# The combinations of u in DRAM: seven pieces of 2 KB per partition in place of one row of 14 KB

## The chip, the core and the metric

The kernel runs on one core of one Trainium2 chip. The metric is device time in microseconds of one execution: the time before is the median of 3 runs. A change is given as the difference to it. In the profile, PE is TensorE, DVE is VectorE, ACT is ScalarE, POOL is GpSimd and SP is SyncE; "ACTq" is an instruction of ACT's queue that issues a DMA. q1 is the DMA queue that SP fills, q10 the one that ACT fills, q0 the one that POOL fills. All three are served by the same 16 DMA engines.

## The reference, cut to what matters

One residual block on a sequence of 512 positions of width 2048. The attention half ends in x. What the change touches is the feed-forward half, DFF = 5632:

```python
h2 = rms_norm(x, norm2_w[l]) * (1.0 + scale2) + shift2
g, u = jnp.split(h2 @ w_ffn_in[l], 2, axis=-1)
x = x + gate2 * ((jax.nn.silu(g) * u) @ w_ffn_out[l])
```

In the kernel "u" stands for the whole product silu(g) * u, a matrix of 512 positions by 5632.

## The kernel before, in words

**Number format and products.** Every operand of a product is split into a high and a low fp32r part, and each product is three matmuls (high by high, high by low, low by high). In the feed-forward half, matrices are multiplied in blocks of 256 by a scheme of 7 products in place of 8 (`BLOCKS = 7`): each operand is turned into 7 combinations of its blocks. A combination is 256 columns wide (`HB`), so the 7 of them are `CW` = 1792 columns, and high and low together are 2 * CW = 3584 columns of 4 bytes: 14 KB per partition, 1792 KB for 128 partitions.

**Units.** The feed-forward half is a table `UNITS` of 264 units, worked through in order by four engines. A unit is 7 products by 2 halves by 3 matmuls, 42 matmuls of 256 columns (lines 827 to 830). The first 176 units are part 1 (w_ffn_in): 22 groups g of 8 units, and each group yields 256 columns of u. The last 88 units are part 2 (w_ffn_out), in three chunks of u (8, 8 and 6 groups of u each, `CHUNKS`). In a chunk, 4 output groups n are worked through, each over all units of the chunk, and every group is accumulated into y.

**The weights.** For each unit SP loads 512 KB of raw weights into one of 4 ring slots `w_raw` (line 548 in part 1, two loads of 256 KB in runs of 1 KB; line 551 in part 2, one load of 512 KB in runs of 2 KB). It may load unit v when `lo_p` and `sums_done` show that unit v - 4 has been read. DVE forms sums of the raw blocks (`sum_first`, line 1415, and lines 1422 and 1427), ACT rounds to the high part (`high_p`, line 1038, and `high_s`, line 1042) and DVE subtracts for the low part (`low_p`, line 1432, and `low_s`, line 1437). The result is one of three `w_slot`. In its step w, DVE first waits for the raw weights of unit w + 3, and only then forms the low part of unit w + 2. PE waits for `lo_p` and `lo_s` of its unit.

**The way of u.** After a group of part 1, DVE and ACT put the 7 combinations of u, high and low, into `u_stage` (lines 1108 and 1532). POOL stores them into the DRAM tensor `u_fm[g]` (line 1742), and signals `u_stored`. ACT must have `u_stored` of the group before when it writes `u_stage` again (`u_high`), a whole group of 8 units later. At the end of part 1, and again in the last output group of the first and second chunk, `mov`, which holds the combinations that all products stream, is replaced: as soon as PE has finished with slice s of the old contents, ACT issues the load of slice s of the next chunk (`load_mov`, line 1119). There are 22 such loads in three transitions of 8, 8 and 6. PE needs slice s again 8 units after it gave it up:

```python
                act.wait_ge(e_unit, v + 1)
                act.wait_ge(u_stored, 16 * (p0 + CHUNKS[nxt]))
                act.dma_start(mov[:, s * 2 * CW:(s + 1) * 2 * CW].bitcast(F32), u_fm[p0 + s]).then_inc(mov_landed[s], 16)
```

ACT's step w of part 1 and 2 is: `high_p(w + 2)`, `high_s(w + 2)`, `load_mov(w - 1)`, then what a group's end needs. So an issue of a load of mov that takes long holds back the weights' high parts behind it.

**y.** Part 2 accumulates in `y_grp`, which POOL loads from `y_fm` (line 1737) and stores back (line 1749) at 1 MB a time, in 2 KB runs, once per output group.

Of the kernel before, what the change touches and what calls it, by code (L numbers as in the profile page):

```python
# [7 lines left out]
P = 128  # L8
ALU = mybir.AluOpType
ACT = mybir.ActivationFunctionType  # L10
F32 = mybir.dt.float32
# [3 lines left out]
S = 512  # L15
# [54 lines left out]
BLOCKS = 7  # L70
CW = BLOCKS * HB
PAIRS = KD // 2
FG = DFF // HB
# [46 lines left out]
def build_block(nc, x, c, w_ada, b_ada, norm1_w, w_in, b_forget, swa_q_norm_w, swa_k_norm_w,  # L120
                swa_sinks, fox_q_norm_w, fox_k_norm_w, w_o_swa, w_o_fox, w_out, norm2_w,
                w_ffn_in, w_ffn_out, consts, out):
    with ExitStack() as ctx:
        def sem(name):
            return ctx.enter_context(nc.semaphore(name))
# [6 lines left out]
        def at(name, offset, cols, dt=F32):  # L132
            assert offset + 4 * cols <= arena_bytes, (name, offset, cols)
            return nc.alloc_sbuf_tensor_at(name, [P, cols], dt, offset=arena_base + offset)
# [38 lines left out]
        mov = at("mov", H, PAIRS * 2 * CW, F32R)  # L173
        blocks_of = [at("blocks0", STORE + 24 * T, 8 * HB), at("blocks1", STORE + 28 * T, 8 * HB)]
        ht = at("ht", STORE + 32 * T, 2 * S)
        u_stage = at("u_stage", STORE + 28 * T, 2 * CW, F32R)
# [12 lines left out]
        for name, cols in (("ident", P), ("ones", P), ("mod", 6 * KD), ("bada", 6 * KD), ("vec", 64),  # L189
# [43 lines left out]
        x_fm = nc.dram_tensor("x_fm", [KD, P, S], F32).ap()  # L233
        gate_fm = nc.dram_tensor("gate_fm", [2 * KD, P, S], F32).ap()
        y_fm = nc.dram_tensor("y_fm", [KD, P, S], F32).ap()
        u_fm = nc.dram_tensor("u_fm", [FG, P, 2 * CW], F32).ap()


        raw_landed = [sem(f"raw_landed{s}") for s in range(RING)]
# [40 lines left out]
        sg_done, u_mul, u_comb, u_hi_done, u_ready, u_stored = (  # L280
            sem("sg_done"), sem("u_mul"), sem("u_comb"), sem("u_hi_done"), sem("u_ready"), sem("u_stored"))
        mov_landed = [sem(f"mov_landed{n}") for n in range(PAIRS)]
# [102 lines left out]
        def ends(v):  # L385

            return UNITS[v][1] if 0 <= v < NV and UNITS[v][2] == UNITS[v][3] - 1 else None
# [458 lines left out]
        def _(act):  # L846
# [45 lines left out]
            with act.Fori(0, G_N // 4) as i:  # L892
                for q in range(4):
                    p = 4 * i + q
# [215 lines left out]
            def load_mov(v):  # L1110

                part, g, s, steps, p, ch, n = UNITS[v]
                nxt = 0 if part == 1 else ch + 1
                if nxt == len(CHUNKS) or s >= CHUNKS[nxt] or (g != FG - 1 if part == 1 else n != OG - 1):
                    return
                p0 = sum(CHUNKS[:nxt])
                act.wait_ge(e_unit, v + 1)
                act.wait_ge(u_stored, 16 * (p0 + CHUNKS[nxt]))
                act.dma_start(mov[:, s * 2 * CW:(s + 1) * 2 * CW].bitcast(F32), u_fm[p0 + s]).then_inc(mov_landed[s], 16)

            def copy_out(m, bk):
                n, tb = divmod(m, TB)
# [10 lines left out]
            for w in range(NV):  # L1133
                if w + 1 < PAIRS:
                    h2_high(w + 1)
                if w + 2 < PAIRS:
                    h2_block(w + 2)
                if w + 2 < NV:
                    high_p(w + 2)
                    high_s(w + 2)  # L1140
                if w >= 1:
                    load_mov(w - 1)
                if ends(w) is not None:
                    evict(ends(w))
                g = ends(w - 1)
                if g is not None and g < FG:
                    silu(g)
                g = ends(w - 3)
                if g is not None and g < FG:
                    u_high(g)  # L1150
                part, g, s, steps, p, ch, n = UNITS[w]
                if w >= 1 and ch == len(CHUNKS) - 1:
                    pn, ps = UNITS[w - 1][6], UNITS[w - 1][2]
                    if UNITS[w - 1][5] == ch and pn > 0 and ps >= 2:
                        copy_out((pn - 1) * TB + ps - 2, 7)
# [439 lines left out]
        def _(pool):  # L1595
            g = nc.gpsimd
# [56 lines left out]
            with pool.Fori(0, A_I) as i:  # L1653
                s = ADA_A + 2 * i
# [72 lines left out]
            def load_y(k):  # L1727

                n = k % OG
                if k == 0:  # L1730
                    pool.wait_ge(y_spilled, 16 * PAIRS)
                    pool.wait_ge(u_stored, 16 * FG)
                elif k >= 2 and k - 2 < OG * (len(CHUNKS) - 1):
                    pool.wait_ge(y_stored[k % 2], 16 * (k // 2))
                elif k >= 2:
                    pool.wait_ge(o_turned, TB * (k - 2 - OG * (len(CHUNKS) - 1) + 1))
                pool.dma_start(y_grp[k % 2][:].rearrange("p (k s) -> p k s", k=4),
                               y_fm[4 * n:4 * n + 4].rearrange("k p s -> p k s")).then_inc(y_landed[k % 2], 16)

            for g in range(FG):  # L1740
                pool.wait_ge(u_ready, g + 1)
                pool.dma_start(u_fm[g], u_stage[:].bitcast(F32)).then_inc(u_stored, 16)  # L1742
            load_y(0)
            load_y(1)
            for k in range(OG * len(CHUNKS)):
                n = k % OG
# [30 lines left out]
```

## Time and profile before

| what | value |
|---|---|
| median of 3 runs | 2795.8 us (2795.72 to 2797.96) |
| the profiled execution, its own time | 2794.91 us |
| its span | 2793.3 us |
| PE busy | 2641.8 us, 95% |
| DVE, ACT, POOL busy | 2045.2, 1040.1, 346.4 us |
| mean granted clock of TensorE | 0.978 of full speed |
| DMA over the span | 487.55 MB, 175 GB/s |
| q1, q10, q0 | 354.10, 44.57, 86.91 MB |
| part 1 (w_ffn_in) begins and ends | about 1338 and 2300 us |

How to read it: the span is the profile's own measure and leaves out 1.6 us of the execution's time. The shares are means over stages of very different kinds: attention until 1330 us, the feed-forward half after that. In the feed-forward half PE is busy nearly all the time but for three short stretches, which begin near 2300, 2470 and 2640 us. A granted clock of 1.00 is TensorE's 2.4 GHz level and 0.5 its 1.2 GHz level, and values between are means over a stretch.

### The profile page before, as it was taken

The page shows a single profiled execution, that of the slowest core. Times are in us where ns is not written, and L with a number is a line of the kernel's source. Part 1 is how long each engine was busy: PE and PEld are TensorE (multiplying, and loading weights), DVE is VectorE, ACT ScalarE, POOL GpSimd, SP SyncE. Part 2 cuts the span into 40 slices and gives each one's busy share as a digit, 9 for nine tenths or more (in the row PEclk, how much of TensorE's full clock was granted, in tenths as well). Part 3 has the DMA queues.
Part 4 walks back from the last instruction along what each step waited for, and adds up shares of the span by engine and source line. Part 5 has one row for each costly group of instructions (what it writes and reads, how often), then busy time and mean ns, then how long its engine had stood idle before and what let it go on. Part 6 is the DMA issues. An engine that isn't in the chain of part 4 may idle for free.

```text
span 2793.3 us, 45382 instructions
## 1 busy us (share of the span) xinstructions
PE 2641.8 (95%) x17052; PEld 2410.8 (86%) x17052; DVE 2045.2 (73%) x3235; ACT 1040.1 (37%) x1377; POOL 346.4 (12%) x340
## 2 busy tenths in 40 slices
PE   4689999999999999999679999999999999999998
PEld 3567888878888888888579999999999999989998
DVE  7978887843333367755678888888888879878696
ACT  4233333333333322222344444444444434333343
POOL 2633322210000011223000000000000000000000
PEclk9799999999999999999889999999999999999999
DMA  9876666533333277777314444444454477494743
GB/s 318 261 221 192 171 177 180 165 96 98 93 102 98 83 225 225 248 229 233 102 59 160 145 139 159 159 141 150 152 163 129 159 282 253 148 358 149 287 151 120
DMA packets 385415, 487.55 MB, mean 175 GB/s; under 512 B 17028, under 2 KB 338840, under 8 KB 379128
## 3 DMA queue, kind: packets, MB, share of 16 engines
q1 hardware_dynamic: 364344, 354.10, 40.8%
q0 software_dynamic: 15648, 86.91, 9.0%
q10 hardware_dynamic: 5280, 44.57, 4.0%
q8 instruction: 98, 1.61, 0.2%
q14 instruction: 45, 0.37, 0.0%
HBM read 415.78 MB, written 69.73 MB: 174 GB/s over the span
## 4 chain that ended last, share of the span: by engine, by line
PE 83%; DVE 6%; DMA 3%; issue 3%; ACT 2%; POOL 2%; SPq 0%; POOLq 0%; DVEq 0%; ACTq 0%
PE bank L827 14%; PE bank L830 14%; PE bank L829 14%; PE bank L579 12%; PE bank L581 12%; PE bank L580 12%; DMA w_raw<-in_w_ffn_out 3%; PE bank L710 1%; DVE w_slot L1432 1%; DVE ada_acc L1203 1%; DVE w_slot L1437 1%; POOL ada_sum L1612 1%; PE bank L590 1%; DVE mov L1499 1%; PE bank L731 1%
## 5 line engine op out<-in xcount | busy, mean ns | idle before, releaser
L827 PE MATMUL bank<-mov,w_slot 128*128 128x256 f32 x3696 | 1057.7, 286 | 63.4 <-DVE mov L1499 27.5
L829 PE MATMUL bank<-mov,w_slot 128*128 128x256 f32 x3696 | 1054.3, 285 | 0.0
L830 PE MATMUL bank<-mov,w_slot 128*128 128x256 f32 x3696 | 1053.9, 285 | 0.0
L827 PEld LDWEIGHTS bank<-mov,w_slot 128*128 128x128 f32 x3696 | 718.4, 194 | 67.4 <-issue 34.3
L829 PEld LDWEIGHTS bank<-mov,w_slot 128*128 128x128 f32 x3696 | 718.4, 194 | 0.0
L830 PEld LDWEIGHTS bank<-mov,w_slot 128*128 128x128 f32 x3696 | 718.2, 194 | 0.0
L1178 DVE TENSOR_TENSOR w_lo<-w_raw,w_hi 128x1024 fp32r<-128x1024 f32 (+1 forms) x196 | 244.7, 1249 | 387.6 <-ACT w_hi L863 387.1
L579 PE MATMUL bank<-h_hi,w_hi 128*128 128x512 f32 x1296 | 515.3, 398 | 0.0
L581 PE MATMUL bank<-h_hi,w_lo 128*128 128x512 f32 x1296 | 505.5, 390 | 0.0
L580 PE MATMUL bank<-h_lo,w_hi 128*128 128x512 f32 x1296 | 504.6, 389 | 0.0
L1038 ACT ACTIVATE w_slot<-w_raw 128x768 fp32r<-128x768 f32 x264 | 223.1, 845 | 581.9 <-PE bank L830 546.6
L863 ACT ACTIVATE w_hi<-w_raw 128x1024 fp32r<-128x1024 f32 (+1 forms) x196 | 205.8, 1050 | 548.1 <-PE bank L581 448.7
L1432 DVE TENSOR_TENSOR w_slot<-w_raw,w_slot 128x768 fp32r<-128x768 f32 x264 | 252.1, 955 | 185.9 <-ACT w_slot L1038 185.9
L1203 DVE SCALAR_TENSOR_TENSOR ada_acc<-w_raw,small_all,ada_acc 128x256 f32<-128x256 f32 x560 | 313.6, 621 | 14.5 <-DMA w_raw<-in_w_ada 14.4
L1437 DVE TENSOR_TENSOR w_slot<-w_sum,w_slot 128x1024 fp32r<-128x1024 f32 x264 | 321.9, 1219 | 1.1 <-ACT w_slot L1042 1.1
L1042 ACT ACTIVATE w_slot<-w_sum 128x1024 fp32r<-128x1024 f32 x264 | 276.2, 1046 | 51.9 <-DVE w_sum L1427 51.9
L579 PEld LDWEIGHTS bank<-h_hi,w_hi 128*128 128x128 f32 x1296 | 243.5, 188 | 52.0 <-issue 2.4
L581 PEld LDWEIGHTS bank<-h_hi,w_lo 128*128 128x128 f32 x1296 | 243.2, 188 | 52.2
L580 PEld LDWEIGHTS bank<-h_lo,w_hi 128*128 128x128 f32 x1296 | 243.6, 188 | 51.0 <-issue 1.9
L1415 DVE TENSOR_TENSOR w_sum<-w_raw 128x512 f32<-128x512 f32 x264 | 182.1, 690 | 50.3 <-DMA w_raw<-in_w_ffn_out 48.1
L1742 POOL DMA_DIRECT2D u_fm<-u_stage x22 | 11.8, 537 | 966.3 <-DVE u_stage L1532 966.3
L1422 DVE TENSOR_TENSOR w_sum<-w_sum,w_raw 128x256 f32<-128x256 f32 x264 | 111.4, 422 | 0.1
(203 smaller groups left out, 2452.5 us busy)
## 6 DMA issues: line engine op xcount, KB each, us to landing
w_raw<-in_w_ffn_in SPq DMA_DIRECT2D x352, 256.0 KB, 3.1
w_raw<-in_w_ada SPq DMA_DIRECT2D x160, 512.0 KB
w_raw<-in_w_ffn_out SPq DMA_DIRECT2D x88, 512.0 KB, 4.5
u_fm<-u_stage POOLq DMA_DIRECT2D x22, 1792.0 KB, 7.1
mov<-u_fm ACTq DMA_DIRECT2D x22, 1792.0 KB, 10.8
w_raw<-in_w_in SPq DMA_DIRECT2D x132, 256.0 KB
w_raw<-in_w_in SPq DMA_DIRECT2D x64, 512.0 KB
shift_raw<-in_w_ada SPq DMA_DIRECT2D x32, 512.0 KB, 8.0
```

The costliest lines, as they stand in the source:

```text
L579: nc.tensor.matmul(bank[b][:], lhsT=whi[:, cols], rhs=xh, start=first_k, stop=False)
L580: nc.tensor.matmul(bank[b][:], lhsT=whi[:, cols], rhs=xl, start=False, stop=False)
L581: mm = nc.tensor.matmul(bank[b][:], lhsT=wlo[:, cols], rhs=xh, start=False, stop=last_k)
L827: nc.tensor.matmul(dst, lhsT=wh, rhs=xh, start=s == 0 and t == 0, stop=False, skip_group_check=True)
L829: nc.tensor.matmul(dst, lhsT=wh, rhs=xl, start=False, stop=False, skip_group_check=True)
L830: mm = nc.tensor.matmul(dst, lhsT=wl, rhs=xh, start=False, stop=last, skip_group_check=True)
L1038: nc.scalar.activation(blk(slot_hi(v), 0, 3), blk(e_raw_slot(v), 1, 3), ACT.Copy).then_inc(hi_p, 1)
L1042: nc.scalar.activation(blk(slot_hi(v), 3, 4), sums(v)[:], ACT.Copy).then_inc(hi_s, 1)
L1178: v.tensor_tensor(lo, raw, hi.bitcast(F32), ALU.subtract).then_inc(lo_done, 1)
L1203: v.scalar_tensor_tensor(out=acc, in0=wk, scalar=ck, in1=acc, op0=ALU.mult, op1=ALU.add).then_inc(ada_mac, 1)
L1432: nc.vector.tensor_tensor(blk(slot_lo(v), 0, 3), blk(e_raw_slot(v), 1, 3), blk(slot_hi(v), 0, 3).bitcast(F32), ALU.subtract).then_inc(lo_p, 1)
L1437: nc.vector.tensor_tensor(blk(slot_lo(v), 3, 4), sums(v)[:], blk(slot_hi(v), 3, 4).bitcast(F32), ALU.subtract).then_inc(lo_s, 1)
```

## The change

`u_fm` gets another shape: [22, 7, 128, 512] in place of [22, 128, 3584]. One piece of 512 numbers (2 KB) of every partition lies in 256 KB in a row, and the 7 pieces of a partition lie 256 KB apart. The contents of `mov` and `u_stage` in SBUF stay as they are. The store and the load are told of it by their access patterns, so each now names 7 pieces of 2 KB per partition, 896 pieces in place of 128. Both still begin with the 128 partitions as the outermost dimension. No engine has an instruction more or less, and none is at another place.

```diff
-        u_fm = nc.dram_tensor("u_fm", [FG, P, 2 * CW], F32).ap()
+        u_fm = nc.dram_tensor("u_fm", [FG, BLOCKS, P, S], F32).ap()
...
-                act.dma_start(mov[:, s * 2 * CW:(s + 1) * 2 * CW].bitcast(F32), u_fm[p0 + s]).then_inc(mov_landed[s], 16)
+                act.dma_start(mov[:, s * 2 * CW:(s + 1) * 2 * CW].bitcast(F32).rearrange("p (b n) -> p b n", b=BLOCKS),
+                              u_fm[p0 + s].rearrange("b p n -> p b n")).then_inc(mov_landed[s], 16)
...
-                pool.dma_start(u_fm[g], u_stage[:].bitcast(F32)).then_inc(u_stored, 16)
+                pool.dma_start(u_fm[g].rearrange("b p n -> p b n"),
+                               u_stage[:].bitcast(F32).rearrange("p (b n) -> p b n", b=BLOCKS)).then_inc(u_stored, 16)
```

## Rows read from the trace of the kernel before

**Rows 1.** The page's part 1: busy time, share of the span and instructions.

```profile
PE 2641.8 (95%) x17052; PEld 2410.8 (86%) x17052; DVE 2045.2 (73%) x3235; ACT 1040.1 (37%) x1377; POOL 346.4 (12%) x340
```

**Rows 2.** Waits of DVE and ACT, 1550 us to the end: total, times, longest.

```profile
POOL u_fm L1742 <- DVE u_stage L1532: 806.4, 20, 50.5
ACT w_slot L1038 <- PE bank L830: 505.0, 204, 4.4
...
DVE w_sum L1415 <- DMA w_raw<-in_w_ffn_out: 48.1, 9, 8.6
...
ACT w_slot L1038 <- DMA w_raw<-in_w_ffn_out: 35.3, 8, 7.5
```

**Rows 3.** Stretches of 20 us, an undisturbed one first: busy us, PEclk, DMA.

```profile
core 0: us, PE busy (x) PEld busy (x) DVE busy (x) ACT busy (x) POOL busy (x), PEclk, DMA share, GB/s
2380.00:2400.00 20.00, 20.00 (x169) 20.00 (x168) 16.32 (x25) 8.10 (x11) 0.00 (x0) 1.00 0.25 81
2300.00:2320.00 20.00, 11.72 (x75) 11.26 (x74) 14.94 (x24) 6.95 (x10) 0.00 (x0) 0.74 0.98 380
2470.00:2490.00 20.00, 13.42 (x89) 12.96 (x89) 15.58 (x24) 6.69 (x9) 0.00 (x0) 0.83 1.02 400
2640.00:2660.00 20.00, 13.62 (x90) 13.00 (x90) 14.51 (x23) 6.57 (x8) 0.00 (x0) 0.83 0.81 315
```

**Rows 4.** The chain that ended last, in order of time: start, us, what.

```profile
2286.13 22.27 DMA w_raw<-in_w_ffn_out
...
2452.19 25.57 DMA w_raw<-in_w_ffn_out
...
2623.09 25.74 DMA w_raw<-in_w_ffn_out
```

**Rows 5.** Line 1119, the loads of mov: issue ns, then landing.

```profile
L1119 ACTq DMA_DIRECT2D mov<-u_fm x22: 326/327/351, 2268.5 to 2646.3; - x22
...
DMA to landing us min/median/max: 7.6/10.8/14.8
```

**Rows 6.** Line 551, the weight loads of E2: issue ns, then landing.

```profile
L551 SPq DMA_DIRECT2D w_raw<-in_w_ffn_out x88: 367/368/368, 2275.0 to 2746.0; - x88
...
DMA to landing us min/median/max: 3.4/4.5/25.7
```

**Rows 7.** DMA queues, 2463 to 2466 us: packets, MB, share of 16 engines.

```profile
q10 hardware_dynamic: 76, 1.08, 84.8%
q1 hardware_dynamic: 77, 0.16, 13.3%
```

**Rows 8.** The same, 2293 to 2297 us, a store of u on its way.

```profile
q0 software_dynamic: 63, 0.90, 52.7%
q10 hardware_dynamic: 63, 0.67, 39.5%
q1 hardware_dynamic: 64, 0.13, 8.4%
```

**Rows 9.** The same, 2265 to 2332 us, all of the first transition.

```profile
q10 hardware_dynamic: 1152, 14.68, 53.9%
```

**Rows 10.** The same, 2441 to 2500 us, the second transition.

```profile
DMA packets 4282, 22.24 MB, mean 377 GB/s; under 512 B 304, under 2 KB 304, under 8 KB 3254
...
q10 hardware_dynamic: 1152, 14.68, 62.6%
```

**Rows 11.** The same, 160.5 to 176 us: x_fm in 2 KB pieces.

```profile
q10 hardware_dynamic: 2112, 4.19, 75.2%
```

**Rows 12.** Line 920, the stores of x_fm on the same queue.

```profile
L920 ACTq DMA_DIRECT2D x_fm<-x_raw x4: 438/839/1374, 160.6 to 162.8; - x4
```

**Rows 13.** Line 439, loads queued behind many others at the start.

```profile
L439 SPq DMA_DIRECT2D shift_raw<-in_w_ada x32: 368/373/6577, 8.7 to 138.2; - x32
```

**Rows 14.** Lines 1742 and 1737 of POOL: stores of u, loads of y_grp.

```profile
L1742 POOL DMA_DIRECT2D u_fm<-u_stage x22: 534/534/570, 1477.8 to 2336.0; - x22
...
L1737 POOL DMA_DIRECT2D y_grp<-y_fm x12: 751/751/768, 2344.3 to 2750.3; - x12
```

## The prediction

> **What bounds the kernel now.** I read the shares first: PE is busy 95% of the span [rows 1], so only a stretch where PE waits or runs at a lower clock can give anything back, and only more of such stretches can cost. The table of waits comes next. In the feed-forward half POOL waits 806 us for its next piece of u, ACT waits 505 us for PE in 204 places, 2.5 us each [rows 2]: both are ahead of PE. One other entry isn't slack: DVE waits 48.1 us for raw weights of w_ffn_out, in 9 places, up to 8.6 us, and ACT 35.3 us for the same [rows 2]. The stretches show what that does to PE [rows 3]. In an undisturbed 20 us PE has 169 matmuls at clock 1.00, with DMA at 0.25. In the three transitions, where `mov` is replaced, it has 75, 89 and 90, at mean clocks of 0.74, 0.83 and 0.83 (full is 2.4 GHz), and DMA is at 0.98, 1.02 and 0.81. The chain names the cause in each of the three: 22.3, 25.6 and 25.7 us are the landing of a single 512 KB load of weights [rows 4]. Such a load takes 4.5 us in the median and 25.7 us at worst [rows 6].
>
> **Why the weights land so late.** In 3 us of the second transition q10 (loads of `mov`) moved 76 packets and q1 (weights) 77, but 1.08 MB against 0.16 MB [rows 7]. While a store of u is also on its way, the three queues have 63, 63 and 64 packets [rows 8]. So each engine serves the queues in turn, one packet each, whatever its size. A packet of q10 is a whole row of 14 KB: 0.848 x 3 us x 16 engines / 76 = 0.54 us. One of q1 is 2 KB: 0.133 x 48 / 77 = 0.083 us. A round of the two takes 0.62 us and gives the weights 16 x 2 KB, which is 53 GB/s. PE wants 0.524 MB for each unit of 42 x 0.12 us = 5.04 us (169 matmuls in 20 us, two of them only overlapping an edge), which is 104 GB/s. The weights get half of what they need, for as long as `mov` is loaded. The ring of 4 slots covers the first units, then everything stops: the idle time sits at the end of each transition, as it should by this account.
>
> **The change, part by part.**
> 1. *The loads of mov, 22 of them, in pieces of 2 KB.* A round becomes 0.083 us for the weights and 0.091 us for `mov`. The latter is from the stores of x_fm, the only transfers on q10 in 2 KB pieces now: 0.752 x 15.5 us x 16 / 2048 pieces [rows 11] (64 of its packets are completions). A round of 0.174 us lets the weights have up to 188 GB/s. They need 104, so they are no longer late. While POOL's queue is active too, with packets of one to two pieces, a round is 0.26 to 0.34 us and the weights can have 126 to 96 GB/s; the ring covers so small a deficit for the 10 to 15 us that it lasts.
>    What comes back: (169 - 75) + (169 - 89) + (169 - 90) = 253 matmuls [rows 3], x 0.12 us = 30.4 us. This counts idle time and the lower clock that follows it together. If the weights are never late there is nothing that lowers the clock, since in the undisturbed stretch it is 1.00.
> 2. *What is late next: mov itself.* Seven pieces cost 7 x 0.091 = 0.637 us against 0.564 us for a row of 14 KB (0.539 x 67 us x 16 / 1024 rows, the other 128 packets being completions [rows 9]), 13% more. Beside weights at 104 GB/s, `mov` gets some 260 GB/s, or 7.0 us per load, while ACT issues one each 5.04 us. The second transition now moves 22.24 MB in 59 us [rows 10]; 8 loads x 128 rows x 0.073 us / 16 engines add 4.7 us, so it ends some 64 us after the first issue. PE needs the last slice 15 units or 75.6 us after that issue. Cover: 11 us. The first slice lands in under 15 us (14.8 at most now [rows 5]) and is needed after 40. Cost: 0. If that cover went, PE would wait for `mov_landed` at the first units of a chunk.
> 3. *The issue on ACT.* It takes 0.33 us for 128 rows [rows 5]. For 512 pieces line 920 shows 0.44 to 1.37 us [rows 12]. In proportion, 896 pieces cost between 0.55 us (0.33 + 2 x 0.11) and 2.4 us (1.37 x 896 / 512). ACT waits 2.5 us per unit for PE [rows 2], so both ends are covered, the upper one barely. I take 1 us per transition for it, 3 us in all, between 0 and the 16 us of the second rival.
> 4. *The store of u on POOL.* Its issue goes from 0.53 us to about 0.97 us (0.75 us for 512 pieces of y_grp [rows 14]), on an engine that waits 806 us [rows 2]. Landing takes perhaps 2 us longer, and `u_high` needs it only a group of 40 us later. Weights of part 1 lose no time to these stores now, so nothing can come back. Cost: 0.
> 5. *DVE, SP, PE*: not touched.
>
> **Sum.** -30.4 + 3 = -27 us. Against the profiled execution's 2794.9 us (0.9 us under the median of the runs) that gives **2768 us**. Unknowns: the clock may drop for other short waits, and a few matmul records may be missing in the stretches; I put 3 us on each side for that.
>
> **A rule that would have it otherwise.** That an engine's turn is one packet of a single row or piece is read from rows 7 and 8. The Trainium skill (DMA: Bandwidth & Descriptors, Queues, rings and completion order) also has the engines go round the queue rows by packet, but says that a packet typically drains 9 to 17 descriptors, 64 at most, before the switch. By that rule the 56 pieces that one engine gets of a load could go in one turn. The trace doesn't agree for today's loads: a load is 8 rows per engine and a weight load 16, so turns of a whole load would give counts of 1 to 2, and they are 1 to 1.
>
> **Rivals.**
> - *A. Forecast: the turns even out, the weights are in time.* 2768 us, 2762 to 2774. For it: the equal counts in rows 7 and 8, q10's 2 KB packets in rows 11. Chance 0.62.
> - *B. Half of it: ACT is held at the issue.* If the queue takes some 130 to 170 pieces per engine and a load now puts in 56 at 7.0 us each, the last two or three loads of a transition wait at their issue, and the high parts behind them. That is some 5 us of PE per transition, 16 us in all: 2794.9 - 30.4 + 16 = 2780 us. For it: at the start of the program, behind many other loads, an issue on SP took up to 6.6 us [rows 13]. Against: only three or four issues per transition come late enough. Chance 0.20.
> - *C. Nothing changes: pieces of one row are served in one turn.* Then `mov` keeps its share and the stalls stay: 2795 us. Against: rows 11 count 2048 separate pieces. Chance 0.07.
> - *D. Slower: the queue takes only about one load's pieces.* Then each of the 19 issues that follow another in a transition waits until the one before it is through. That is 7.0 - 5.04 = 2 us beyond the unit, or 4 us with the fixed part of a landing, so 37 to 76 us of PE, 57 in the middle: 2794.9 - 30.4 + 57 = 2821 us. It decides as soon as the wait per issue is over 30.4 / 19 = 1.6 us. Against: line 920 issued 4 x 32 pieces per engine between 160.6 and 164.2 us [rows 12] while moving them took 0.752 x 15.5 = 11.7 us [rows 11], so some 95 pieces were outstanding at the end. Chance 0.08.
> - Anything else (a gain over 35 us, an effect of the DRAM's layout): 0.03.
>
> **How the numbers follow.** The predicted time is A's. The range, 2761 to 2788 us, holds A with its 3 us on each side and nearly all of B; C and D and the rest are left out, 0.18. A measurement of this kernel can tell about 0.2% (5.6 us) from no change. Faster by more than that: A, B and half of the rest, 0.83. Same: C and the thin upper end of B, 0.08. Slower: D and the rest, 0.09.
>
> **What would show it.** Right: q10's and q1's packets are all of 2 KB and equal in number in a transition; a w_ffn_out load lands in under 12 us everywhere; the waits of DVE and ACT for w_raw, 48.1 and 35.3 us, are gone; PE has 169 matmuls in each 20 us at clock 1.00; landings of `mov` grow to 12 to 20 us and nobody waits for them. Step 3 would be wrong if line 1119's issue takes more than 2.5 us and PE waits for w_slot; that is B, or D where it happens at every load. C would show as `mov` still landing in 10.8 us with weight loads of 25 us. A new wait of PE for `mov` would show step 2 wrong.

## The result, and the profile after

The changed kernel takes 2784.7 us in the median of 6 runs (2782.6 to 2789.9), against 2796.9 us for the kernel before (6 runs, 2794.1 to 2799.4): a ratio of 0.9958, 95% interval 0.9946 to 0.9970. That is 12.1 us saved, where 27 us was forecast. The time lies inside the stated range of 2761 to 2788 us. The profiled execution takes 2785.0 us with a span of 2783.5 us, 9.8 us under the span before.

The page's busy times:

```profile
PE 2641.8 (95%) x17052; PEld 2411.3 (87%) x17052; DVE 2045.6 (73%) x3235; ACT 1038.7 (37%) x1377; POOL 356.6 (13%) x340
```

The waits from 1550 us to the end, as in rows 2:

```profile
DVE w_slot L1433 <- ACT w_slot L1038: 170.3, 97, 6.9
...
ACT w_slot L1038 <- issue: 13.2, 2, 7.5
...
DVE w_sum L1416 <- DMA w_raw<-in_w_ffn_out: 6.3, 4, 2.3
```

The waits for raw weights are nearly gone: DVE's went from 48.1 to 6.3 us, and ACT's 35.3 us have no row any more [rows 2]. Two rows have grown or are new. DVE waits for ACT's high parts up to 6.9 us at a time, and ACT sat idle 13.2 us in two places "<- issue", which means that nothing the profile shows held it.

The three transitions, in stretches of 70, 70 and 60 us that hold all of each:

```profile
core 0: us, PE busy (x) PEld busy (x) DVE busy (x) ACT busy (x) POOL busy (x), PEclk, DMA share, GB/s
2262.00:2332.00 70.00, 65.62 (x526) 65.44 (x525) 56.75 (x86) 29.73 (x34) 1.80 (x2) 0.95 0.89 327
2430.00:2500.00 70.00, 63.95 (x522) 63.78 (x522) 54.29 (x91) 24.72 (x28) 3.01 (x4) 0.95 0.93 344
2600.00:2660.00 60.00, 56.35 (x446) 55.97 (x445) 48.39 (x82) 20.09 (x23) 2.48 (x4) 0.94 0.90 323
```

An undisturbed kernel has 585, 585 and 503 matmuls in these stretches (from the experiment without loads, below), 1673 together. Here there are 1494, so 179 x 0.12 us = 21.5 us of PE is still lost, of the 30.4 us that I had counted before [rows 3]. In the same stretches the kernel before has 491, 505 and 421 matmuls, 1417 together. The 77 that are won are 9.2 us, which is nearly all of the 9.8 us by which the span is shorter. Line 1119, the loads of `mov`, and line 551, the weights, give issue ns and landing us:

```profile
L1119 ACTq DMA_DIRECT2D mov<-u_fm x22: 366/659/10072, 2268.0 to 2629.4; - x22
...
DMA to landing us min/median/max: 8.6/22.0/25.9
```

```profile
L551 SPq DMA_DIRECT2D w_raw<-in_w_ffn_out x88: 367/368/368, 2274.5 to 2736.3; - x88
...
DMA to landing us min/median/max: 3.4/4.9/11.2
```

Weights land in 11.2 us at worst, in place of 25.7 [rows 6]. The issue of a load on ACT takes up to 10.1 us, in place of 0.35 [rows 5]. The queues from 2293 to 2297 us, the stretch of rows 8 (packets, MB, share):

```profile
q0 software_dynamic: 205, 0.84, 51.9%
q10 hardware_dynamic: 202, 0.41, 27.4%
q1 hardware_dynamic: 203, 0.38, 24.8%
```

The three queues still have the same count of packets, 202 to 205, but q1 and q10 now move nearly the same bytes, 0.38 and 0.41 MB. A packet of q0, the store of u that POOL issued, carries 4 KB (0.84 MB in 205 packets), that is two pieces. Last, ACT in the first transition, in order of time (start, us, and in brackets the idle time before):

```profile
2287.51 0.37 ACTq L1119 DMA_DIRECT2D mov<-u_fm  x1
...
2292.17 7.30 ACTq L1119 DMA_DIRECT2D mov<-u_fm  x1
...
2299.57 0.85 ACT L1038 ACTIVATE w_slot<-w_raw 128x768 fp32r<-128x768 f32 x1 [5.71 <-issue]
2299.68 5.90 ACTq L1119 DMA_DIRECT2D mov<-u_fm  x1
...
2305.91 4.34 ACTq L1119 DMA_DIRECT2D mov<-u_fm  x1
```

The fifth load is issued in 0.37 us, the next three take 7.30, 5.90 and 4.34 us. The first of them makes the next high part late. It begins 7.5 us after the one before it (2292.06 us) in place of 5.04 us, so it is 2.5 us late (the rest of its 5.71 us of idle time is ACT's usual wait for PE), and PE does not stop for it. PE stops behind the second. The chain that ended last, in order of time, in the first and in the third transition:

```profile
2301.37 4.26 issue
...
2305.68 0.61 ACT blocks L1093
...
2631.07 8.43 issue
2639.56 0.85 ACT w_slot L1038
2640.43 0.96 DVE w_slot L1433
```

Line 1093 is ACT's copy of a finished bank (`evict`), which it makes at the end of a group of units and without which PE can't begin the next group. It stands in ACT's queue behind the seventh load, and PE waits 4.4 us for it; in the second transition it is the same, 6.0 us. In the third it is the high part that stands behind the last load, and from there the delay goes over DVE's low part to PE. The stop costs more than its own length: from 2301 to 2314 us PE has 51 matmuls where 108 would fit, at a mean granted clock of 0.74.

### The profile page after: what moved, and what is told of

The parts are those of the page before. It is cut to its first block, busy times and chain, and to the rows that moved or that the text cites. A ratio compares the mean times of both kernels' runs of the same rounds, so it can differ in the third digit from the quotient of the medians.

```text
span 2783.5 us, 45382 instructions
## 1 busy us (share of the span) xinstructions
PE 2641.8 (95%) x17052; PEld 2411.3 (87%) x17052; DVE 2045.6 (73%) x3235; ACT 1038.7 (37%) x1377; POOL 356.6 (13%) x340
## 4 chain that ended last, share of the span: by engine, by line
PE 88%; DVE 4%; issue 3%; POOL 2%; ACT 2%; DMA 1%; SPq 0%; POOLq 0%; ACTq 0%; DVEq 0%
PE bank L827 16%; PE bank L829 15%; PE bank L830 15%; PE bank L579 12%; PE bank L581 12%; PE bank L580 12%; PE bank L710 1%; PE bank L590 1%; POOL ada_sum L1613 1%; DVE mov L1500 1%; PE bank L731 1%; PE bank L699 1%; DVE ada_acc L1204 1%; PE bank L686 1%; POOL w_lo L1640 1%
## 5 line engine op out<-in xcount | busy, mean ns | idle before, releaser
L1204 DVE SCALAR_TENSOR_TENSOR ada_acc<-w_raw,small_all,ada_acc 128x256 f32<-128x256 f32 x560 | 314.7, 623 | 14.5 <-DMA w_raw<-in_w_ada 14.5
L1743 POOL DMA_DIRECT2D u_fm<-u_stage x22 | 20.8, 943 | 953.4 <-DVE u_stage L1533 953.4
```

The lines of the kernel that those rows point to most:

```text
L1204: v.scalar_tensor_tensor(out=acc, in0=wk, scalar=ck, in1=acc, op0=ALU.mult, op1=ALU.add).then_inc(ada_mac, 1)
```

## The experiments

Theory 1, after the result: DMA queues are served a packet at a time, so that pieces bring the weights their share. But ACT is held at an issue when the pieces of its earlier loads pile up in its queue, and that gives more than half of the gain back. Theory 2: what is left is DMA bandwidth, since small or scattered pieces move more slowly.

**four_pieces.** The number of pieces per partition alone is changed, from 7 of 2 KB to 4 of 3.5 KB.

```diff
-        u_fm = nc.dram_tensor("u_fm", [FG, BLOCKS, P, S], F32).ap()
+        u_fm = nc.dram_tensor("u_fm", [FG, 4, P, 896], F32).ap()
...
-                act.dma_start(mov[:, s * 2 * CW:(s + 1) * 2 * CW].bitcast(F32).rearrange("p (b n) -> p b n", b=BLOCKS),
+                act.dma_start(mov[:, s * 2 * CW:(s + 1) * 2 * CW].bitcast(F32).rearrange("p (b n) -> p b n", b=4),
...
```

> The loads and stores of u in four pieces of 3.5 KB per partition, 32 per engine and load. Theory 1 (the queues are served one packet each, and ACT is held at its issue once some 128 pieces per engine are outstanding): a round of the two queues is 0.083 + 0.15 us, the weights can have about 140 GB/s, and three loads are only 96 pieces, so ACT's issue stays under 0.6 us and both stalls are gone: 27 us less than before, about 2770 us. Theory 2 (what is left of the stalls is DMA bandwidth, since small pieces move more slowly): between before and the change, 2783 to 2788 us, with PE still idle some 5 us in each transition.

Measured: 2768.2 us against 2796.1 us, ratio 0.9896 (0.9880 to 0.9913), 28 us saved. The transitions, then lines 1119 and 551:

```profile
2262.00:2332.00 70.00, 70.00 (x586) 70.00 (x585) 62.40 (x96) 32.65 (x39) 1.51 (x2) 1.00 0.90 345
2430.00:2500.00 70.00, 70.00 (x585) 69.98 (x584) 59.17 (x97) 26.87 (x30) 3.02 (x4) 1.00 0.98 375
2600.00:2660.00 60.00, 60.00 (x502) 60.00 (x501) 50.77 (x82) 24.61 (x29) 2.26 (x3) 1.00 0.92 343
```

```profile
L1119 ACTq DMA_DIRECT2D mov<-u_fm x22: 366/366/4126, 2271.6 to 2618.4; - x22
...
DMA to landing us min/median/max: 7.5/21.4/29.0
```

```profile
L551 SPq DMA_DIRECT2D w_raw<-in_w_ffn_out x88: 367/368/368, 2278.1 to 2718.5; - x88
...
DMA to landing us min/median/max: 3.4/5.4/14.5
```

There are 586, 585 and 502 matmuls: no loss at all. Weights land in 14.5 us at worst. One part of the expectation was wrong: issues did grow, up to 4.1 us (22 of them, median 0.37). In the second transition:

```profile
2457.02 1.78 ACTq L1119 DMA_DIRECT2D mov<-u_fm  x1
...
2467.10 4.13 ACTq L1119 DMA_DIRECT2D mov<-u_fm  x1
```

The sixth load of that transition is the first to be held. Holds of this length fit into the time for which ACT is ahead of PE, and PE never waited. Theory 2 falls.

**two_pieces.** The same edit with `[FG, 2, P, 1792]` and b=2: pieces of 7 KB.

> Two pieces of 7 KB, 16 per engine and load. Theory 1: a round is 0.083 + 0.28 us, the weights can have 90 GB/s of the 104 that PE wants, so they run a little late near the end of a transition; ACT is never held. 2772 to 2780 us, weight loads at worst 12 to 16 us. Theory 2: pieces of 7 KB move as fast as whole rows, so this would be the best of all sizes: under 2775 us and better than four pieces.

Measured: 2788.2 us, ratio 0.9971 (0.9959 to 0.9982), 8 us above the upper end of what theory 1 gave. ACT is never held (no issue over 0.38 us), so what is lost is lost to the weights. Line 551, then the queues from 2290 to 2300 us:

```profile
DMA to landing us min/median/max: 3.4/4.4/20.0
```

```profile
q10 hardware_dynamic: 321, 2.09, 50.1%
q0 software_dynamic: 209, 1.50, 35.8%
q1 hardware_dynamic: 320, 0.62, 16.1%
```

Counts are equal again for q1 and q10, 320 and 321, and q1 moved 0.62 MB in 10 us, 62 GB/s. I had worked with 90 GB/s, for two queues. The third queue, with a store of u in pieces of 7 KB too, takes turns from both. In the second transition it is the transfers of y: from 2460 to 2470 us q0 has 229 packets beside 370 of q10 and 372 of q1, and q1 moves 0.70 MB, 70 GB/s. The direction agrees with theory 1, and theory 2, by which this had to be the best size, is wrong by 20 us against four pieces.

**fourteen_pieces.** `[FG, 14, P, 256]` and b=14: pieces of 1 KB.

> Fourteen pieces of 1 KB, 112 per engine and load. Theory 1: already the second load of a transition puts more than 128 pieces into the queue, ACT is held at nearly every issue until about one load is left, and the stalls exceed those of before: 2800 to 2815 us, issues of 5 us or more from the second load on, weights never late. Theory 2: the pieces cost some 5% more DMA time than those of 2 KB, 2787 to 2795 us.

Measured: 2800.4 us, ratio 1.0011 (1.0001 to 1.0020), at the low end of theory 1's range and above theory 2's. Weights land within 10.3 us. Line 1119:

```profile
L1119 ACTq DMA_DIRECT2D mov<-u_fm x22: 366/5298/9915, 2273.6 to 2651.6; - x22
```

The median issue takes 5.3 us. So the gain of the pieces is all given back at ACT's queue. Holds begin with the third or fourth load, not with the second as expected.

**issue_on_pool.** The change's layout; POOL issues the 22 loads of `mov`, after the same two waits and the same unit, placed among its stores of u and its transfers of y.

```diff
-                if w >= 1:
-                    load_mov(w - 1)
...
+            def load_mov(nxt, s):
+                p0 = sum(CHUNKS[:nxt])
+                v = E1_V - PAIRS + s if nxt == 0 else E1_V + OG * sum(CHUNKS[:nxt]) - CHUNKS[nxt - 1] + s
+                pool.wait_ge(e_unit, v + 1)
+                pool.wait_ge(u_stored, 16 * (p0 + CHUNKS[nxt]))
+                pool.dma_start(mov[:, s * 2 * CW:(s + 1) * 2 * CW].bitcast(F32).rearrange("p (b n) -> p b n", b=BLOCKS),
+                               u_fm[p0 + s].rearrange("b p n -> p b n")).then_inc(mov_landed[s], 16)
...
```

> The layout of the change, seven pieces of 2 KB, with the 22 loads of mov issued by POOL in place of ACT, each after the same waits. Theory 1: ACT isn't held at anything any more and the weights keep their turns (POOL's packets carry two pieces, so a round is 0.083 + 0.16 us and the weights can have 134 GB/s): 2768 to 2773 us, no waits of ACT or PE in the transitions. If POOL itself is held at an issue, only y is behind it, with 30 us of slack. Theory 2: the same bytes in the same pieces leave the time at the change's 2785 us.

Measured: 2766.6 us, ratio 0.9892 (0.9875 to 0.9909). The second transition:

```profile
2430.00:2500.00 70.00, 70.00 (x586) 70.00 (x585) 57.43 (x94) 26.35 (x31) 9.66 (x11) 1.00 0.98 366
```

The other two have 586 and 502 matmuls: no loss. POOL's issues take 0.93 to 0.95 us each and are never held, although the loads land as late as in the change (23.5 us in the median, 22.0 there). Nobody needs them earlier.

**rows_on_pool.** The same, with rows of 14 KB as in the kernel before.

> The layout of before (rows of 14 KB), with the 22 loads of mov issued by POOL. It separates the two things that issue_on_pool had at once, the pieces and the engine. Theory 1 (the queues are served one packet each): a row of 14 KB on q0 takes the same turn from the weights as on q10, so the weights are late again and the time is that of before, 2793 to 2800 us, with weight loads of 15 to 25 us. Rival: what helped in issue_on_pool was that ACT has one duty less, or that POOL's queue is served with less weight; then 2775 us or less here too.

Measured: 2795.6 us, ratio 0.9996 (0.9987 to 1.0005). Line 551:

```profile
DMA to landing us min/median/max: 3.4/4.4/25.8
```

With whole rows it is of no use who issues. So the two parts are separate: pieces help the weights, and another engine's queue helps ACT.

**four_pieces_on_pool.** Both remedies together.

> Four pieces of 3.5 KB, loads of mov issued by POOL. Theory 1: both causes of stalls are gone already with either, so nothing is left to win: 2765 to 2770 us, the same as four_pieces and issue_on_pool within 3 us. Rival (each of these still has short stalls of its own that the other removes): 2760 us or less.

Measured: 2769.7 us (2767.8 to 2778.4), ratio 0.9914 (0.9899 to 0.9930). Nothing is left to win, as theory 1 has it. But it isn't free of stalls: 558 matmuls in the second transition where 585 fit, and 481 in the third where 502 fit. The queues from 2460 to 2470 us:

```profile
q0 software_dynamic: 464, 3.13, 77.8%
q1 hardware_dynamic: 464, 0.89, 24.6%
```

Turns are equal again, but a packet of q0 carries 6.7 KB on average, nearly two pieces of 3.5 KB. That leaves the weights 89 GB/s of the 104 that PE wants, and the longest landing of line 551 is 16.8 us. With pieces of 2 KB on the same queue (issue_on_pool) it is 12.9 us. So the size that counts is the packet's, and POOL's packets are larger than the pieces.

**no_loads_of_mov.** Line 1119 and PE's wait for `mov_landed` are left out.

```diff
-                if part == 2 and n == 0:
-                    pe.wait_ge(mov_landed[s], 16 * (ch + 1))
...
-                act.dma_start(mov[:, s * 2 * CW:(s + 1) * 2 * CW].bitcast(F32), u_fm[p0 + s]).then_inc(mov_landed[s], 16)
```

> Leaves out the 22 loads of mov and PE's waits for them, so part 2 multiplies with what mov held before. It measures the price of the transitions as a whole. Theory 1: 30 us less than before, 2765 to 2768 us, that is as much as the best of the kernels with loads, since in those the loads are hidden entirely. Rival (the transitions of four_pieces and issue_on_pool still cost something): 5 us or more below them, under 2762 us.

Measured: 2767.8 us, ratio 0.9900 (0.9885 to 0.9915), 29.6 us under before. The transitions:

```profile
2262.00:2332.00 70.00, 70.00 (x585) 70.00 (x585) 62.86 (x96) 32.45 (x38) 1.07 (x2) 1.00 0.40 138
2430.00:2500.00 70.00, 70.00 (x585) 70.00 (x585) 58.91 (x97) 26.67 (x30) 3.01 (x4) 1.00 0.49 166
2600.00:2660.00 60.00, 60.00 (x503) 60.00 (x502) 50.59 (x82) 24.27 (x29) 2.25 (x3) 1.00 0.53 179
```

This is the price of all three transitions, and four_pieces and issue_on_pool have won all of it: their intervals overlap with this one's.

**seven_pieces_close.** The change's pieces, but in DRAM each partition's seven lie close together, with unused bytes between them so that they stay seven: `u_fm` is `[FG, P, BLOCKS * (S + 16) + 16]`, and the store and the load both take 512 of each 528 numbers.

> Seven pieces of 2 KB as in the change, but in DRAM they lie close together, row by row: each piece is followed by 64 bytes that nothing uses, each partition's seven by 64 more, so that they stay separate pieces. Theory 1 (only the number and the size of the pieces count): the change's time, 2782 to 2788 us, with the same issues of 4 to 10 us. Rival (the 256 KB between the pieces cost something in the DRAM, and the 12 to 17 us that are missing against four pieces come from it): 2775 us or less.

Measured: 2784.3 us, ratio 0.9956 (0.9940 to 0.9972): the change's own time and ratio. Line 1119:

```profile
L1119 ACTq DMA_DIRECT2D mov<-u_fm x22: 366/560/9590, 2272.4 to 2633.3; - x22
```

It has the same long issues. So whether the pieces lie 256 KB apart or close together is of no account here.

**paced_on_act.** The change as it is, ACT on q10, but the loads are spread over 11 units in place of 8.

```diff
+            PACE = (0, 1, 3, 4, 6, 7, 9, 10)
...
+                first = [E1_V - PAIRS + OG * sum(CHUNKS[:c]) for c in range(len(CHUNKS))]
+                due = [(c, PACE.index(v - f)) for c, f in enumerate(first) if v - f in PACE]
+                if not due or due[0][1] >= CHUNKS[due[0][0]]:
...
```

> The change as it is (seven pieces of 2 KB, issued by ACT on q10), but the loads of a transition are issued after its units 0, 1, 3, 4, 6, 7, 9 and 10 in place of 0 to 7: one per 7.2 us, which is about the time that one load takes beside the weights, in place of one per 5.04 us. PE still needs slice s only before unit 8 + s. Theory 1 (ACT is held because the pieces of earlier loads pile up in its queue): no pile, issues under 1.5 us, 2768 to 2773 us. Rival (an issue of 896 pieces is slow whenever the DMA engines are busy): issues of 4 us or more remain, and the time is 2782 us or more.

Measured: 2767.3 us (2766.5 to 2771.2) against 2795.2 us, ratio 0.9903 (0.9886 to 0.9919). The loads, now line 1122:

```profile
L1122 ACTq DMA_DIRECT2D mov<-u_fm x22: 366/366/1347, 2269.9 to 2628.8; - x22
```

The longest issue is 1.35 us, with DMA at 1.02 in the second transition, 377 GB/s. It isn't the engines' load that holds ACT, then, but the pile in its own queue. Same pieces, same queue, same engine: without the pile the 17 us that the change missed are there (2784.7 to 2767.3 us).

**issue_on_both.** ACT issues the even slices, POOL the odd ones.

```diff
+                if s % 2:
+                    return
                 p0 = sum(CHUNKS[:nxt])
                 act.wait_ge(e_unit, v + 1)
...
```

> Seven pieces of 2 KB; the even slices of mov are loaded by ACT on q10, the odd ones by POOL on q0. The bytes and the time of each issue are those of the change, but q10 gets one load per 10 us. Theory 1: q10's backlog stays under two loads, so ACT's issues stay short; the weights have one turn of three, about 16 x 2 KB per 0.34 us or 96 GB/s, a little under what PE wants, so a few waits for weights may stay: 2768 to 2775 us. Rival (the hold comes from the load on the DMA engines as a whole, not from q10's own backlog): 2780 us or more, with issues on ACT of 4 us or more.

Measured: 2768.5 us, ratio 0.9905 (0.9889 to 0.9922), as theory 1 has it. ACT's longest issue is 0.38 us, although DMA stands at 1.02 in the second transition. There are a few waits for weights (19.7 us of DVE in 11 places, most of it covered).

**rows_paced.** The pace of paced_on_act with rows of 14 KB.

> The layout of before (rows of 14 KB), with the pace of paced_on_act: one load of mov per 7.2 us. Theory 1 (weights have 53 GB/s while a row load is on its way and all of the engines else): a load of 1.84 MB moves at 378 GB/s in 4.9 us, in which the weights get 0.26 MB; in the other 2.3 us they can have 0.8 MB or more. Together that is over the 0.75 MB that PE wants in 7.2 us, so outside the few us with y or u on q0 the weights are in time: 2768 to 2776 us, weight loads at worst 15 us. Rival (a turn of 14 KB is too long for the weights at any pace): 2785 us or more.

Measured: 2785.2 us, ratio 0.9965 (0.9953 to 0.9977). A miss for theory 1 as I had put it in numbers, and the time lies where the rival had it, at 2785 us or more. The chain still has three long landings of weights:

```profile
2284.94 18.46 DMA w_raw<-in_w_ffn_out
...
2448.06 20.51 DMA w_raw<-in_w_ffn_out
...
2616.06 20.49 DMA w_raw<-in_w_ffn_out
```

The first was issued at 2284.94 us, and from 2286 to 2289 us q1 has no packet at all, although its load is outstanding:

```profile
q10 hardware_dynamic: 48, 0.67, 89.6%
q0 software_dynamic: 4, 0.06, 4.6%
```

So there are stretches in which the weights get no turn at all; 48 rows of 14 KB went first in this one. That is the first landing only. During the second, q1 is served throughout: from 2458 to 2463 us it has 159 packets and moves 0.32 MB, 64 GB/s, beside 200 packets of y on q0 and 75 of q10. My estimate counted neither. What the run does show is that pace without pieces wins only 11 us, where pieces and pace win 28.

## Why the prediction was wrong

The likeliest case, A, at 2768 us, did not come; the second rival, B, did. The time lies in the range only because the range had been drawn to hold B as well. Of the 27 us that were forecast, 12.1 came.

1. *What bounds the kernel and why the weights are late.* Right. The recoverable time was put at 30.4 us; no_loads_of_mov gives 29.6 us.
2. *Step 1, the turns of the queues.* Right for the change: equal counts with equal bytes, the waits for weights gone. The steady turns aren't the whole of it for rows of 14 KB, as rows_paced shows. For two_pieces I left out the third queue.
3. *Step 2, mov isn't late.* Right. Landing takes 22.0 us in the median (10.8 before) and up to 25.9, and no wait of PE for `mov` appears in the change. I had put the landings at 12 to 20 us. paced_on_act loads the last slices three units later still, and there the cover is used up: PE waits for `mov` in two places, 1.5 us together.
4. *Step 3, the issue on ACT: this is the step that failed.* It was costed as "1 us per transition ..., 3 us in all", from the 0.55 to 2.4 us of an issue in proportion to its pieces. An unhindered issue of 896 pieces takes only 0.37 us, less than the lower end. What counts is the queue behind it. When the sixth load of the first transition is issued at 2292.2 us, five loads of 57 entries per engine (56 pieces and a completion) have gone in, 4560 in all, and q10 had moved 2924 by then, and 2486 when the fifth was issued at 2287.5 us (both counted from 2267.9 us):

```profile
q10 hardware_dynamic: 2924, 5.89, 66.4%
```

```profile
q10 hardware_dynamic: 2486, 5.03, 70.2%
```

That leaves (4560 - 2924) / 16 = 102 entries per engine at the sixth, which is held for 7.3 us, and (3648 - 2486) / 16 = 73 at the fifth, which is not. In place of the 3 us of the forecast, the three transitions lost 21.5 us of PE; by the medians the change misses 17.5 of the 29.6 us that no_loads_of_mov wins. The step also looked at the high parts alone. In two of the three transitions what PE waited for was the copy of a bank, which stands behind the loads in ACT's queue too. I had seen the sign of it: that SP's issues took 6.6 us behind many others [rows 13], and that the loads come every 5.04 us but take 7.0. From these the backlog at the sixth issue can be worked out: after 5 x 5.04 us, 25.2 / 7.0 = 3.6 loads are through and 1.4 are not, some 80 entries per engine, where 102 were measured. I gave that 0.20 because only three or four issues per transition come late enough. It takes only those.
5. *Rival B* had the mechanism, and 16 us of cost, or 2780 us; it measured 17.5 us by the medians, and 2784.7 us. Its place, the last two or three loads of a transition, is that of the issues over 4 us. But in the second and third transitions ACT is held from the fourth load on (2.77 and 3.92 us for it).
6. *Step 4, the store of u.* Right: 0.94 us per issue for 0.97, landing 8.4 us in place of 7.1. POOL's own load of y waits for a store of u once, 9.4 us in place of 7.8. C and D did not come; line 920's issues spoke rightly against D.
7. *The rule of the Trainium skill (DMA: Bandwidth & Descriptors, Queues, rings and completion order) that a turn drains 9 to 17 descriptors, 64 at most.* By it, the 56 pieces of a load could have gone in one turn. The equal counts of packets in the 2 KB pieces (203 and 202 above) and the gone waits don't agree with it: rival C did not come.

**What stays open.** What exactly fills up. It is not a plain count of entries. In the change, the fourth load of the second transition (2450.48 us) is held 2.77 us, when q10 has moved this much of the three before it (2436.3 to 2450.4 us):

```profile
q10 hardware_dynamic: 1234, 2.49, 52.7%
```

That is (3 x 912 - 1234) / 16 = 94 entries per engine. The load after it finds 114, worked out the same way, and is held only 0.94 us. In four_pieces the fifth load of the third transition is held 2.82 us (q10 from 2600.6 to 2618.4 us):

```profile
q10 hardware_dynamic: 891, 3.10, 44.9%
```

(4 x 528 - 891) / 16 = 76. In fourteen_pieces the third load of the second transition is held 4.65 us (2446.3 to 2456.1 us):

```profile
q10 hardware_dynamic: 1805, 1.83, 61.4%
```

(2 x 1808 - 1805) / 16 = 113, while the third load of its first transition finds 105 and is issued in 0.37 us. So long holds begin somewhere from 76 to 113 entries in these runs, later with smaller pieces; the one issue of 1.35 us in paced_on_act comes with some 55. Not tried: the store alone or the load alone in pieces.

## What to carry to other kernels

When a bulk load shares the DMA engines with a stream whose loads are needed at a fixed rate, the bulk load's piece size sets the stream's share, because the queues take turns by packet: cut the bulk rows until the stream has its rate. On POOL's queue, pieces of 2 and 3.5 KB went two to a packet here, so reckon with the packet. But count the pieces per engine that are outstanding on the issuing queue, loads issued less loads drained: in these runs, from some 75 to 110 on, the issuing engine stands still for microseconds, and with it whatever else it does, also work that has nothing to do with the loads. Use the fewest pieces that give the stream its rate (four here), or issue from an engine with nothing else to do, or issue no faster than the loads drain.

## What the hardware showed that I had not expected

In this case, a queue with outstanding work got nothing for some microseconds: q1 had no packet from 2286 to 2289 us in rows_paced, just before and as a store of u on q0 began its first packets, and its load took 18.5 us. Why, was not settled. And POOL's queue took 8 loads of 896 pieces in a row with issues of 0.93 to 0.95 us each, where ACT's held its issuer for up to 10.1 us with the same loads, at nearly the same landing times.
